# A hybrid decoder step on one core: two ScalarE jobs moved between normalised tiles, and one more input unit computed as a split product

### Which function is being tuned?

```python
def trunk_layer(x, ...):
    h = x @ w_in                       # 20 output tiles of 128: the input units 0 to 19
    u_a, q_b, k_b, v_b, q_c, k_c, v_c, g_c = split(h)
    ya = s5_branch(u_a, ...)           # units 0, 1: complex diagonal scan
    yb = stick_breaking(q_b, k_b, v_b) # units 2 to 7
    yc = retention(q_c, k_c, v_c, g_c) # units 8 to 19
    x = layer_norm(ALPHA * x + concat(rms(ya), rms(yb), yc) @ w_out)
    f = conv_ffn(x, ...)               # 44 up tiles, causal convolution of width 3, gate, down product
    return layer_norm(ALPHA * x + f)
x = layer_norm(x_in); x = trunk_layer(x) twice     # float32 throughout
```

### What was edited?

In each layer's input norm, the third raw unit's correction moves from behind the eighth tile of x to behind the fifth; in layer 1 the copy of the S5 inputs moves to the same place. Layer 1's input unit 5 becomes a split unit: ScalarE casts its weights after the high parts of x, and VectorE subtracts its low part ahead of unit 6's. The home of its high part is D, which unit 9 uses after it.

```diff
-EARLY = [list(range(8, 20)), list(range(6, 20))]
+EARLY = [list(range(8, 20)), list(range(5, 20))]
...
-EARLY_AT = ["ABCDABCDAEFA", "ABCDABCDABDEFA"]
+EARLY_AT = ["ABCDABCDAEFA", "DABCDABCDABDEFA"]
...
                     E.did(f(x[:, t], z[:, t], ACT.Identity, scale=gb[:, t:t + 1], bias=gb[:, KT + t:KT + t + 1]), "x")
                     if t == 3:
                         correction(1)
+                    if t == 4:
+                        correction(2)
+                        if AT[L]["b0"] < RAW:
+                            s5_evac(L, 0)
                     if L == 0 and t == 2:
                         s5_turns_up(0, 0)
-                if AT[L]["b0"] < RAW:
-                    s5_evac(L, 0)
-                correction(2)
...
                     if i == (5, 3)[L]:
                         upper_early(L)
+                        if L > 0:
+                            split_hi_early(L, 5)
...
                     lower_early(L, 0)
                     lower_early(L, 1)
+                    split_lo_early(L, 5)
                     split_lo_early(L, 6)
                     split_lo_early(L, 7)
```

### What did one profiled run look like?

The page is one execution under the profiler, slowest core; times in us unless marked ns, Lnnn a source line. Parts: engine busy times, 40 slices in busy tenths (PEclk is TensorE's granted clock), DMA queues, the critical chain, the costliest instruction groups (busy, mean ns, idle before and its releaser), DMA issues.

```text
span 657.9 us, 14257 instructions
## 1 busy us (share of the span) xinstructions
PE 649.7 (99%) x5424; PEld 619.4 (94%) x5424; DVE 547.9 (83%) x1161; ACT 431.1 (66%) x724; POOL 122.5 (19%) x160
## 2 busy tenths in 40 slices
PE   9999999999999999999999999999999999999997
PEld 7789989989999999999987998998999999999996
DVE  7899989889998988789678896898999898884753
ACT  7878568777666666645848953976867666654343
POOL 0170030230222221200227020104022222220011
PEclk9999999999999999999999999999999999999999
DMA  8776633666674655563457563475666465556411
GB/s 322 248 279 218 194 106 137 232 151 205 215 248 158 197 190 181 193 200 130 161 170 243 179 215 121 133 253 141 225 203 210 143 202 185 191 180 204 166 43 66
DMA packets 43206, 122.33 MB, mean 186 GB/s; under 512 B 5570, under 2 KB 15202, under 8 KB 42626
## 3 DMA queue, kind: packets, MB, share of 16 engines
q1 hardware_dynamic: 40754, 115.68, 52.9%
q0 software_dynamic: 1088, 4.11, 2.7%
q10 hardware_dynamic: 1296, 1.63, 0.7%
HBM read 115.79 MB, written 5.61 MB: 185 GB/s over the span
## 4 chain that ended last, share of the span: by engine, by line
PE 87%; DVE 10%; ACT 1%; issue 1%; DMA 0%; DVEq 0%; ACTq 0%
PE ps L492 21%; PE ps L493 21%; PE ps L494 21%; PE ps L504 4%; PE ps L505 4%; PE ps L506 4%; PE ps L556 2%; PE ps L485 2%; DVE z L1633 1%; DVE z L1641 1%; DVE w_lo L1729 1%; DVE z L1575 1%; DVE acc L1596 1%; PE ps L879 1%; PE ps L673 1%
## 5 line engine op out<-in xcount | busy, mean ns | idle before, releaser
L1729 DVE TENSOR_TENSOR w_lo<-ring,w_hi 128x1024 fp32r<-128x1024 f32 x144 | 176.5, 1228 | 30.2 <-ACT w_hi L1074 28.6
L492 PE MATMUL ps<-x_hi,w_hi 128*128 128x264 f32 x672 | 191.0, 284 | 1.0 <-DVE x_lo L1679 1.0
L493 PE MATMUL ps<-x_lo,w_hi 128*128 128x264 f32 x672 | 190.4, 283 | 0.0
L494 PE MATMUL ps<-x_hi,w_lo 128*128 128x264 f32 x672 | 190.3, 283 | 0.0
L1074 ACT CAST w_hi<-ring 128x1024 fp32r<-128x1024 f32 x144 | 149.9, 1043 | 58.5 <-PE ps L494 56.6
L492 PEld LDWEIGHTS ps<-x_hi,w_hi 128*128 128x128 f32 x672 | 126.5, 188 | 1.9 <-issue 1.8
L493 PEld LDWEIGHTS ps<-x_lo,w_hi 128*128 128x128 f32 x672 | 126.6, 188 | 0.0
L494 PEld LDWEIGHTS ps<-x_hi,w_lo 128*128 128x128 f32 x672 | 126.0, 187 | 0.0
L492 PE MATMUL ps<-hff_hi,w_hi 128*128 128x264 f32 x352 | 100.2, 285 | 0.0
L494 PE MATMUL ps<-hff_hi,w_lo 128*128 128x264 f32 x352 | 99.9, 284 | 0.0
L493 PE MATMUL ps<-hff_lo,w_hi 128*128 128x264 f32 x352 | 99.7, 283 | 0.0
(11 more groups left out here) (415 smaller groups left out, 1318.9 us busy)
## 6 DMA issues: line engine op xcount, KB each, us to landing
ring<-in_units SPq DMA_DIRECT2D x187, 512.0 KB, 3.6
kv<-in_kpool SPq DMA_DIRECT2D x32, 128.0 KB, 2.4
kv<-in_vpool SPq DMA_DIRECT2D x32, 128.0 KB, 2.7
SR<-in_sret SPq DMA_DIRECT2D x2, 1024.0 KB, 6.1
out_rsample<-SR POOLq DMA_DIRECT2D x2, 1024.0 KB, 5.7
out_kv<-hb ACTq DMA_DIRECT2D x2, 528.0 KB, 5.6
VBC<-v_rows POOLq DMA_DIRECT2D x8, 128.0 KB, 3.7
out_y<-x SPq DMA_DIRECT2D x3, 264.0 KB, 2.1
```

Source lines behind the costliest of these rows:

```text
L492: mm(out, wh, hi, start=start, stop=False)
L493: mm(out, wh, lo, start=False, stop=False)
L494: return mm(out, wl, hi, start=False, stop=stop)
L1729: E.did(tt(w_lo[:, slot], ring[:, ring_slot(L * UNITS + i)], w_hi[:, slot].bitcast(F32), ALU.subtract), "w_lo")
```

### How fast was the old version?

| | before |
|---|---|
| median of 3 runs | 659.67 us (659.55 to 660.66) |
| profiled execution, its own time | 659.67 us, span 657.9 us |
| PE busy | 649.7 us, 99% of the span |
| DVE busy | 547.9 us, 83% |
| ACT busy | 431.1 us, 66% |
| chain that ended last | PE 87%, DVE 10%, ACT 1%, issue 1% |

### What happened to the run time?

Run time stayed within half a per cent, up by 0.14%.

| | before | changed |
|---|---|---|
| median | 660.01 us (659.52 to 660.66, 22 runs) | 660.76 us (660.42 to 661.55, 22 runs) |
| ratio to the kernel before | | 1.0014, 95% interval 1.0007 to 1.0020 |
| profiled execution, span | 657.9 us | 658.6 us |

What follows compares the result with a forecast made beforehand. TensorE, busy for 99% of the span, was taken to bound the kernel where the change acts. Layer 1's +0.2 us and layer 0's +0.3 us sum to +0.5 us: 660.2 us, range 659.0 to 661.4.

Steps and rivals of the forecast that it cites:

- The saving of the split unit: Layer 1's unit 5 on TensorE: a split unit costs 2.92 us, a plain one 3.74, giving back about 0.8 us.
- Unit 5's wait: Layer 1: S5 work begins 1.9 us sooner, unit 5's low part ends near 356.2, TensorE waits 1.0 us for it.
- Layer 1's sum: Unit 5 of layer 1 ends about 0.2 us later than before, its saving eaten by the wait: +0.2 us.
- Layer 0's wait for x: Layer 0's unit 3: sixth tile of x comes at about 25.1, needed at 24.55; TensorE loses some 0.6 us.
- The 0.3 us that was to come back in layer 0: Layer 0: of TensorE's 0.6 us loss, 0.3 us comes back where it had waited 0.3 us for VectorE.
- The order in layer 1: Layer 1's unit 3 still gets its last tiles of x just in time despite the moved correction and S5 copy.

### Why was the prediction right, and which step missed?

**The outcome.** Predicted was no change, 660.2 us, which is 0.5 us above the 659.67 us that the kernel before took in its first three executions, with costs in both layers. Measured were 660.76 us against 660.01 over 22 executions each, a ratio of 1.0014 (1.0007 to 1.0020): of the 0.56 us between forecast and measured time 0.34 us is this base, the rest the sum. The main cause is two waits of TensorE, which is busy for 98% of the span, so that little else can make up for them. In layer 0 ScalarE prepares the moved correction ahead of the last three tiles of x, unit 3 on TensorE waits for them, and 0.46 us are lost: with only this move the stretch from layer 0's unit 3 to layer 1's unit 3 took 322.59 us, against 322.12 before and 322.58 in the changed kernel. In layer 1 unit 5, now a split unit (three products of rounded high parts and low parts in place of each float32 one), must wait until 356.46 us for VectorE to compute the low part of its weights, and that takes back more than the split saves: the stretch from unit 3 to the end of unit 5 is 0.36 us longer in the changed kernel, and 0.37 us longer with layer 1's part of the change alone.

**The saving of the split unit: right in sign, a bit large.** About 0.8 us was predicted (3.74 - 2.92). In place, the plain unit 5 took 358.86 - 355.20 = 3.66 us and the split one 359.56 - 356.56 = 3.00, a saving of 0.66 us. The row of the kernel before behind its plain unit 5:

```profile
358.86 0.38 PE L836 MATMUL ps<-cst,zsb 128*128 128x128 f32 x2
```

The 3.74 was half the length of a row over two units, which counts the last matmul to its end, while 2.92 runs from start to start; and the first split product after the wait took 0.20 us where the others take 0.12. The page FP8 and Floating Point Precision of the Trainium skill, section TensorE Precision Notes, says that true FP32 takes four passes through the array. The trace agrees roughly: a plain matmul takes 3.66 / 8 = 0.46 us, 3.8 times the 0.12 us of one split product.

**Unit 5's wait: right.** Predicted was that VectorE's S5 work begins 1.9 us sooner, that unit 5's low part ends near 356.2 and that TensorE waits 1.0 us. Measured, from layer 1's unit 3 on, S5 begins 1.92 us sooner, the low part ends at 356.46 in a trace that runs 0.34 us late there, and the wait is 1.07 us. With VectorE's S5 scan put behind the low part, the wait fell to 0.37 us and the stretch up to the end of unit 5 by 0.84 us, which shows the wait as the cause; 0.44 us then came back where TensorE takes up the S5 results.

**Layer 1's sum: predicted 0.2 us, 0.36 us in the traces.** The saving was 0.1 to 0.2 us smaller. And the kernel before has a wait there of its own, ahead of the sample scores, which TensorE computes just before unit 5. It is about 0.0 to 0.7 us from trace to trace and grows with the time that SyncE takes to issue the last four transfers of the cached keys (3.62 us beside 0.08 us of wait, 4.16 beside 0.70). A plain unit 5 is delayed by it: in the four kernels with one the stretch from unit 3 to the end of unit 5 took 14.23 us and this wait. A split one starts when its low part is there in any case: with waits of 0.18 and 0.59 us the stretch took 14.89 and 14.90 us. Layer 1's cost is therefore between 0 (14.9 us against 14.23 + 0.70) and 0.7 us (against 14.23), 0.36 us beside the 0.30 us of the trace before: part of that figure is chance.

**Layer 0's wait for x: right, a bit large.** Predicted was that the correction, moved ahead of the last three of the eight tiles of x, delays the sixth tile and that unit 3 on TensorE loses some 0.6 us; measured were 0.46 us: the sixth tile came at 24.91 us, and unit 3 stood until 24.96.

**The 0.3 us that was to come back in layer 0: the step that missed.** The prediction let TensorE recover 0.3 us where it had waited for VectorE's `bpow`, a factor of the S5 branch. It did so at first: counted from unit 3 it was there only 7.98 - 7.77 = 0.21 us behind. Before, then after the change:

```profile
29.98 0.63 PE L609 MATMUL ps<-cst,bpow 128*128 128x128 f32 x4 [0.29 <-DVE bpow L1807]
```

```profile
30.07 0.60 PE L609 MATMUL ps<-cst,bpow 128*128 128x128 f32 x4
```

But the delay had also gone into ScalarE. Unit 3 ended later, so ScalarE, which had not waited for it before, copied its result later, and with it came later what stood behind:

```profile
26.17 0.38 ACT L1352 COPY hb<-ps 128x264 f32<-128x264 f32 x1
```

```profile
26.71 0.38 ACT L1353 COPY hb<-ps 128x264 f32<-128x264 f32 x1 [0.50 <-PE ps L485]
```

VectorE, which needs ScalarE's S5 tables, went from a wait of 0.49 us to one of 1.38 us: it was ready 0.43 us sooner, and the tables came 0.45 us later. Its timeline before and after the change:

```profile
34.03 0.69 DVE L1880 SCALAR_TENSOR_TENSOR tab<-tab 128x512 f32<-128x512 f32 x1 [0.49 <-ACT low L1212]
```

```profile
34.48 0.69 DVE L1883 SCALAR_TENSOR_TENSOR tab<-tab 128x512 f32<-128x512 f32 x1 [1.38 <-ACT low L1213]
```

From there to the S5 scan's results VectorE's timeline names no further wait, before or after, so the results come later too (by 0.35 us on the traces' clocks), and TensorE, which already waited 0.31 us for them, waits 0.60 us, here before and after:

```profile
55.05 0.43 PE L652 MATMUL ps<-P,cf 128*32 128x128 f32 x8 [0.31 <-DVE sfin L1928]
```

```profile
55.40 0.42 PE L652 MATMUL ps<-P,cf 128*32 128x128 f32 x8 [0.60 <-DVE sfin L1931]
```

Counted from unit 3, TensorE is 33.31 - 32.84 = 0.47 us behind at this place: what came back at `bpow` was lost again. So layer 0 cost 0.46 us and not the 0.3 us predicted; that the two are so close is luck, as a wait taken too long hides half of the recovery that did not last. That TensorE waited for the S5 results was in the list of waits on which the prediction rested; what it did not follow is the chain that leads to them. The page PSUM — Partial Sum Buffer of the Trainium skill, section Engine vs sequencer instructions, calls the queues of ScalarE and VectorE strict FIFO. The rows agree: ScalarE's work from the late copy to these tables moved with it, each by 0.44 to 0.54 us.

**The order in layer 1: right.** There the last tiles of x were to come just in time although the correction and the S5 copy stand ahead of them. They did, with no wait at unit 3, and the new order alone in layer 1, with unit 5 plain, left the time at 659.88 us, ratio 0.9997 (0.9988 to 1.0006).

What stays open: the timed intervals, some 0.001 wide to each side, do not separate the halves of the change from each other; that split rests on the traces, one for each kernel. Executions of one kernel lie up to 1.1 us apart in the comparison of before and after, and the changed kernel's trace is of its fastest execution (660.42 us).

### What carries over to other kernels?

Moving work forward in an engine's queue moves the work that it overtakes back: the gain counts only where someone waits for the moved work, the loss wherever a busy engine follows the overtaken one closely (here 0.1 to 0.2 us of slack against a 0.6 us insertion). A cheaper form of a product is worth its saving only if its additional operands are there on time, so compare the time at which the last operand is there with the time at which the product may start. And a wait that disappears has given nothing back until the next wait down the same chain is checked: here 0.3 us was regained and lost again 25 us later.

### What did the hardware show beside it?

TensorE's clock fell after a wait of 3 us and not after one of 1 us in the traces of this case. In the kernel with the split unit and the old order on ScalarE TensorE was idle for 3.12 us ahead of unit 5; its trace in stretches of 1 us (busy time of PE, PEld, DVE, ACT and POOL, granted clock, DMA share, GB/s):

```profile
358.00:359.00 1.00, 0.00 (x0) 0.00 (x0) 1.00 (x2) 0.99 (x2) 0.95 (x1) 1.00 0.95 389
359.00:360.00 1.00, 0.84 (x4) 0.87 (x5) 1.00 (x2) 1.00 (x2) 1.00 (x2) 0.54 0.12 45
360.00:361.00 1.00, 1.00 (x6) 1.00 (x6) 1.00 (x2) 0.05 (x1) 0.36 (x1) 0.50 0.00 0
```

The granted clock falls to 0.50, which is 1.2 of 2.4 GHz, and products start every 0.22 us where they start every 0.12 us at full clock. Unit 5 then takes 4.48 us where the changed kernel takes 3.00, which adds 1.5 us to the 3.1 us of the wait itself. In the changed kernel, with 1.07 us of idle at the same place, the granted clock stays at 1.00, as it does after 2.20 us of idle at the start of the first trace. The page TensorE: Matmul & The Clock Gate of the Trainium skill, section "Wait — 56ns, not 53.3ns?", gives the spacing at the low level as the columns by 1.2 GHz; for 264 columns an estimate by it is 0.22 us, and the trace agrees.
